# Hybrid pool/HGRN2 decoder step on 8 cores: three of four gated tiles of each group turned by VectorE in 32x32 blocks through DRAM

## The chip, the cores and the metric

The kernel is one program that runs on all 8 cores of a Trainium2 chip, in two dies of four (cores 0 to 3, 4 to 7). Each core takes one prompt sequence of 2048 tokens (with 16 learned tokens ahead of it) and 16 of the 128 sample rows; the cores exchange nothing. The metric is the device time of the slowest core, in microseconds.

## What is computed

One decoder layer and a final norm, cut to what matters here:

```python
h = _rmsnorm(x, g_mix)
u, q, f, v, og, ga, gb = split(h @ w_in)          # 512,512,512,512,512,1024,1024 columns
ya = (pooled(u) grouped-linear w_pool) * pool_scale @ w_a
fg = lb + (1 - lb) * sigmoid(f);  k = 1 - fg;  S_t = diag(fg_t) S_{t-1} + k_t outer v_t
o  = S_t^T silu(q_t)                               # 4 heads, dk = dv = 128
o  = _rmsnorm(o, g_onorm) * silu(og)               # per head, then the gate
yb = o.reshape(B, L, 512).astype(x.dtype) @ w_b
x  = x + (sigmoid(ga) * ya + sigmoid(gb) * yb) @ w_out
x  = x + square(relu(_rmsnorm(x) @ w_up)) @ w_down
y  = _rmsnorm(x, g_final)
```

The gated rows `o` come out of the recurrence with tokens on the partitions. `yb` needs them with features on the partitions, because a matmul contracts over partitions. How these rows are turned is what the change is about.

## The kernel before

**Tiling.** The 2048 tokens go in four groups g of 512, each of four tiles t of 128 tokens; k = 4g + t numbers the tiles. The first phase (to about 431 us) runs projections, recurrence, merge and output projection group by group; the second (to the end) is the MLP, 32 `up_unit` and four `down_tile` per group. Every engine has its own hand-written program, and semaphores tie them. The order of units in each engine's program is the order of the work: nothing reorders it.

**One group of the first phase on TensorE (PE).** Four f units, eight `o_unit` of the group before, four v, four u, four q units (L431 and L492; 8 matmuls of 128x512 each, or pairs of 128x272 at L428/L429 in group 0). Then `recurrence_and_a(g)`: among og and ga units each tile has an `r_a` (four transposes of k at L608, then scores A = k·q at L618/L619, in two halves of 64 key rows: 64 weight columns against 128 moving columns, and 64 against 64) and an `r_o` (L633 state update, L639 A·v, L642 q·state). `r_p` (L654) turns the gated tile `ob` with four 128x128 transposes into PSUM, and ScalarE's `obT_ev` (L1133) copies it to `obT`. `ya_unit` (L515) and, in `b_and_samples(g)`, `yb_unit` (L527) are the 4-matmul products with w_a and w_b; `yb_unit(g, 0)` waits for all four tiles of `obT`, and comes right after `gb_unit(g, 1)`.

**VectorE (DVE).** Per tile: `A_ev` (L1558, masked copy of A into `AT`, which `r_o` waits for), `norm1` (L1570), `norm2` (L1584: gate and norm, writes `ob`), `T_` (L1564), `smb` (L1551), and eight `ya_ev` (L1592) spread among them. At a group's start it runs `o_add` (L1633, frees the PSUM banks of `o_unit`), `scan`, `delta`, `k_`, `h2_turn` (L1461, a 128x1024 bf16 transpose in 32x32 blocks whose result goes through DRAM, 64 KB per DMA) and four `v_ev` (L1482).

**GpSimd (POOL)** issues all weight loads on its own DMA queue (q0): w_b, the last block of w_in and w_out during group 0, the eight blocks of w_up during group 3, each as soon as the block it overwrites has been used. **SyncE (SP)** issues all other DMAs in one program order on another queue (q1): x rows (`load_n`, `load_r`), x1 and h2 stores, sample states. A wait in that program holds back everything behind it.

**Samples.** In groups 1 and 2 `sample_kv` (DVE), `sample_cast` (ScalarE, L1162) and `sample_o` (PE, L705) update eight sample states each; the last two of eight `sample_o` run between the f units of the next group. PSUM banks of the feature units are a ring of four or eight; a unit waits until the one that had the bank before it has been read.

Of the kernel before, what the change touches and what calls it, by code (L numbers as in the profile page):

```python
# [10 lines left out]
ALU = mybir.AluOpType  # L11
# [32 lines left out]
    "pk_in", "sp_in", "wp_in", "wa_in", "wb_in", "wo_in", "gf_in", "f2_in", "st_in", "row_out", "nps_out", "nhp_out", "vs_out", "vs_in",  # L44
# [50 lines left out]
def build_program():  # L95
# [31 lines left out]
    vsd = nc.dram_tensor("vsd", [16, 512], BF16, kind="Internal").ap()  # L127
    h2t = nc.dram_tensor("h2t", [128, 65 * 256], BF16, kind="Internal").ap()

    with ExitStack() as es:  # L130
# [103 lines left out]
        obT = view(o_obT, 4 * 528, BF16).rearrange("p (c n) -> p c n", c=4)  # L234
# [12 lines left out]
        ob = [view(o_ob + 1024 * i, 512, BF16) for i in range(2)]  # L247
        xnsp = view(o_ob, 1024, BF16)
# [108 lines left out]
        def xuse(kind, g):  # L357

            n = {"N": 2 * g if g else 1, "R": 2 * g + 3 if g < 3 else 8, "D": 9 + g}[kind]
            return 16 * n  # L360

# [24 lines left out]
        def _(h):  # L386
# [131 lines left out]
            def yb_unit(g, m):  # L518
# [3 lines left out]
                if m == 0:  # L522
                    h.wait_ge(S["obT"], bti(4 * g + 3))
                    if g == 0:
                        h.wait_ge(S["foldb"], 1)
                for c in range(4):
                    i = h.matmul(ps[:, b, :], lhsT=wb[:, c, m * 128:(m + 1) * 128], rhs=obT[:, c, 0:512], start=(c == 0), stop=(c == 3))  # L527
# [11 lines left out]
            def yb_samples():  # L539
                b = 7  # L540
                h.wait_ge(S["ktT"], kti(15))
                h.wait_ge(S["obT"], bti(16))
                for m in range(8):
                    for c in range(4):
                        i = h.matmul(ps[:, b, 16 * m:16 * m + 16], lhsT=wb[:, c, m * 128:(m + 1) * 128], rhs=obT[:, c, 512:528], start=(c == 0), stop=(c == 3))
# [43 lines left out]
            def meta_keys():  # L589
                h.wait_ge(S["kt"], 4)  # L590
                for k in range(4):
                    i = h.transpose(out=psT[0:32, k, :], in_=kt[:, k, 0:32], identity=ident_b)
# [9 lines left out]
            def r_a(g, t):  # L602
# [42 lines left out]
            def r_p(k):  # L645
# [3 lines left out]
                b, free = banks.one(("obT", k), S["obT"], bti(k))  # L649
# [66 lines left out]
            def first_recurrence_and_a():  # L716
# [19 lines left out]
                r_p(0)  # L736
# [7 lines left out]
                r_p(1)  # L744
# [7 lines left out]
                r_p(2)  # L752
# [6 lines left out]
            def recurrence_and_a(g):  # L759
# [14 lines left out]
                r_p(4 * g)  # L774
# [6 lines left out]
                r_p(4 * g + 1)  # L781
# [8 lines left out]
                r_p(4 * g + 2)  # L790
# [190 lines left out]
        def _(h):  # L981
# [30 lines left out]
            def f_ev(g, m):  # L1012
# [5 lines left out]
                if g > 1:  # L1018

                    h.wait_ge(Sss[m], 32 * (g - 1))  # L1020
                if g == 0:
# [17 lines left out]
            def exps(g, m):  # L1039
# [12 lines left out]
                h.activation(out=T2[i][:, c:544], in_=T2[i][:, c:544], func=AF.Exp, scale=-1.0).then_inc(S["ex_"], 1)  # L1052

# [120 lines left out]
            def first_recurrence_and_a():  # L1174
# [19 lines left out]
                obT_ev(0)  # L1194
# [5 lines left out]
                obT_ev(1)  # L1200
# [7 lines left out]
                obT_ev(2)  # L1208
# [5 lines left out]
            def recurrence_and_a(g):  # L1214
# [18 lines left out]
                obT_ev(k)  # L1233
# [8 lines left out]
                obT_ev(k + 1)  # L1242
# [8 lines left out]
                obT_ev(k + 2)  # L1251
# [75 lines left out]
            for g in range(1, 4):  # L1327
# [19 lines left out]
                h2c(g - 1, 2)  # L1347
                exps(g, 3)
                h2c(g - 1, 3)
                for m in range(4):  # L1350
# [81 lines left out]
        def _(h):  # L1432
# [39 lines left out]
            def v_ev(g, t):  # L1472
# [6 lines left out]
                else:  # L1479
                    if g > 0:  # L1480
                        h.wait_ge(S["O_mm"], 4 * (g - 1) + t + 1)
# [90 lines left out]
            def norm2(k):  # L1572
# [3 lines left out]
                if k >= 2:  # L1576
                    h.wait_ge(S["ob_tr"], bti(k - 2))
# [848 lines left out]
```

## Time and profile before

| | us |
|---|---|
| median of 3 runs | 890.25 (890.21 to 891.85) |
| the profiled execution, its own time | 889.5 |
| its span, slowest core (core 3) | 888.0 |
| spans of the 8 cores | 885.5 to 888.0 |
| PE busy | 862.3 (97%) |
| DVE, ACT, POOL busy | 453.6, 336.1, 209.1 |

The profile is of one execution. PE busy counts overlapping matmuls as one stretch. To see what a unit costs, read the distance from its first start to the next unit's first start in the timeline: a 128x512 matmul is listed with 379 ns, but a chain of eight starts the next unit after 1.73 us. DMA shares in a windows row are the mean busy share of the core's 16 DMA engines (they can read over 1.00).

### The profile page before, as it was taken

The page shows a single profiled execution, that of the slowest core. Times are in us where ns is not written, and L with a number is a line of the kernel's source. Part 1 is how long each engine was busy: PE and PEld are TensorE (multiplying, and loading weights), DVE is VectorE, ACT ScalarE, POOL GpSimd, SP SyncE. Part 2 cuts the span into 40 slices and gives each one's busy share as a digit, 9 for nine tenths or more (in the row PEclk, how much of TensorE's full clock was granted, in tenths as well). Part 3 has the DMA queues.
Part 4 walks back from the last instruction along what each step waited for, and adds up shares of the span by engine and source line. Part 5 has one row for each costly group of instructions (what it writes and reads, how often), then busy time and mean ns, then how long its engine had stood idle before and what let it go on. Part 6 is the DMA issues. An engine that isn't in the chain of part 4 may idle for free.

```text
span 888.0 us, 14909 instructions; the slowest of 8 cores (885.5 to 888.0 us)
## 1 busy us (share of the span) xinstructions
PE 862.3 (97%) x4946; PEld 428.7 (48%) x4946; DVE 453.6 (51%) x707; ACT 336.1 (38%) x599; POOL 209.1 (24%) x285
## 2 busy tenths in 40 slices
PE   3999999999999999999999999999999999999997
PEld 2667744554445544554444444444444444444444
DVE  4787547688758878575664213442233412334232
ACT  3576455563637455431243212332123311233311
POOL 5074313455064533535100100001000010000200
PEclk9999999999999999999999999999999999999999
DMA  9999915444272525997999413001141001300001
GB/s 184 175 166 221 205 48 165 120 132 129 73 215 67 173 72 115 236 180 128 157 188 188 185 48 122 1 10 63 48 129 40 1 25 48 120 1 1 22 30 48
DMA packets 55974, 94.96 MB, mean 107 GB/s; under 512 B 3661, under 2 KB 29021, under 8 KB 55372
## 3 DMA queue, kind: packets, MB, share of 16 engines
q0 software_dynamic: 15280, 30.41, 22.8%
q1 hardware_dynamic: 40268, 63.04, 22.4%
q8 instruction: 42, 0.69, 0.3%
q10 hardware_dynamic: 352, 0.56, 0.2%
q14 instruction: 32, 0.26, 0.1%
HBM read 98.70 MB, written 26.16 MB: 141 GB/s over the span
## 4 chain that ended last, share of the span: by engine, by line
PE 86%; DVE 6%; ACT 2%; issue 2%; DMA 2%; POOL 1%; DVEq 0%; ACTq 0%; SPq 0%; POOLq 0%
PE ps L904 25%; PE ps L966 23%; PE ps L431 14%; PE ps L492 5%; PE ps L515 3%; PE ps L428 2%; PE ps L429 2%; PE ps L527 2%; PE ps L956 2%; DVE arena L1640 1%; PE ps L568 1%; PE ps L454 1%; DVE arena L1495 1%; DVE arena L1461 1%; DMA arena<-xp 1%
## 5 line engine op out<-in xcount | busy, mean ns | idle before, releaser
L904 PE MATMUL ps<-arena 128*128 128x512 bf16 x1024 | 222.0, 379 | 0.0
L966 PE MATMUL ps<-arena 128*128 128x512 bf16 x960 | 208.0, 379 | 0.0
L904 PEld LDWEIGHTS ps<-arena 128*128 128x128 bf16 x1024 | 100.0, 98 | 121.0 <-issue 0.9
L431 PE MATMUL ps<-arena 128*128 128x512 bf16 x672 | 154.5, 379 | 0.0
L966 PEld LDWEIGHTS ps<-arena 128*128 128x128 bf16 x960 | 93.8, 98 | 113.5 <-issue 0.4
L1846 DVE TENSOR_TENSOR arena<-arena 128x512 bf16<-128x512 f32 x128 | 88.1, 689 | 114.7 <-ACT arena L1368 114.7
L1368 ACT ACTIVATE arena<-ps 128x512 f32<-128x512 f32 x128 | 76.4, 597 | 143.0 <-PE ps L904 138.0
L1974 POOL TENSOR_SCALAR arena<-arena 128x1 f32<-128x1 f32 (+3 forms) x67 | 16.4, 245 | 449.5 <-ACT arena L1381 405.6
L1381 ACT ACTIVATE arena<-arena 128x1024 bf16<-128x1024 f32 (+3 forms) x35 | 36.1, 1032 | 192.9 <-DVE arena L1873 168.6
L431 PEld LDWEIGHTS ps<-arena 128*128 128x128 bf16 x672 | 64.0, 98 | 73.6 <-issue 1.3
L1873 DVE SCALAR_TENSOR_TENSOR arena<-ps,arena 128x1024 f32<-128x1024 f32 x15 | 19.3, 1284 | 119.6 <-PE ps L966 119.5
L492 PE MATMUL ps<-arena 128*128 128x512 bf16 x256 | 58.1, 379 | 2.1 <-DVE arena L1633 2.1
L2026 POOL TENSOR_TENSOR arena<-arena 128x527 f32<-128x527 f32 (+3 forms) x40 | 47.4, 1186 | 32.3 <-DVE arena L1504 16.9
L568 PE MATMUL ps<-arena 128*128 128x512 bf16 x240 | 52.5, 379 | 0.0
L1977 POOL TENSOR_TENSOR arena<-arena 128x1 f32<-128x1 f32 (+3 forms) x67 | 47.0, 702 | 10.3 <-POOL arena L1974 0.8
L1969 POOL TENSOR_TENSOR arena<-arena 128x512 bf16<-128x512 bf16 x32 | 37.1, 1163 | 48.8 <-DVE arena L1599 48.4
L428 PE MATMUL ps<-arena 128*128 128x272 bf16 x192 | 45.4, 279 | 0.6 <-DVE arena L1653 0.4
L429 PE MATMUL ps<-arena 128*128 128x272 bf16 x192 | 45.4, 279 | 0.0
L1894 DVE SCALAR_TENSOR_TENSOR arena<-arena 128x1024 f32<-128x1024 f32 (+1 forms) x16 | 20.5, 1284 | 40.9 <-POOL arena L1977 40.9
L492 PEld LDWEIGHTS ps<-arena 128*128 128x128 bf16 x256 | 24.4, 98 | 31.9 <-issue 3.5
L1965 POOL TENSOR_TENSOR arena<-arena 128x512 f32<-128x512 f32 x16 | 17.4, 1089 | 93.4 <-DVE arena L1529 72.9
L568 PEld LDWEIGHTS ps<-arena 128*128 128x128 bf16 x240 | 23.5, 98 | 28.3
(175 smaller groups left out, 937.6 us busy)
## 6 DMA issues: line engine op xcount, KB each, us to landing
arena<-xp SPq DMA_DIRECT2D x32, 512.0 KB, 5.9
arena<-w_in POOLq DMA_DIRECT2D x8, 1024.0 KB, 26.7
x1d<-arena SPq DMA_DIRECT2D x16, 512.0 KB, 5.4
arena<-w_up POOLq DMA_DIRECT2D x8, 1024.0 KB, 18.4
arena<-x1d SPq DMA_DIRECT2D x16, 512.0 KB, 4.9
y_p<-arena SPq DMA_DIRECT2D x15, 512.0 KB, 2.9
h2t<-arena SPq DMA_DIRECT2D x65, 64.0 KB, 4.0
arena<-sth SPq DMA_DIRECT2D x16, 256.0 KB, 3.6
```

Of the source, the lines that this page charges most:

```text
L428: h.matmul(ps[:, b, 0:272], lhsT=w, rhs=H[:, k, 0:272], start=(k == 0), stop=(k == 7))
L429: i = h.matmul(ps[:, b + 1, 0:272], lhsT=w, rhs=H[:, k, 272:544], start=(k == 0), stop=(k == 7))
L431: i = h.matmul(ps[:, b, :], lhsT=w, rhs=H[:, k, 0:512], start=(k == 0), stop=(k == 7))
L492: i = h.matmul(ps[:, b, :], lhsT=H[:, k, c:c + 128], rhs=W[:, k, :], start=(k == 0), stop=(k == 7))
L568: i = h.matmul(ps[0:rows, b, :], lhsT=mT[:, k, 128 * t:128 * t + rows], rhs=wo[:, k, half * 512:(half + 1) * 512], start=(k == 0), stop=(k ...
L904: i = h.matmul(ps[:, b, :], lhsT=W[:, k, c:c + 128], rhs=h2[hT_of(g)][:, 0:16, k, :], start=(k == 0), stop=(k == 7))
L966: i = h.matmul(ps[0:rows, b + half, :], lhsT=aT[:, f, 128 * t:128 * t + rows], rhs=wdn[f][:, half * 512:(half + 1) * 512], start=(f == 0), ...
L1368: h.activation(out=rt[f % 2][:, 0:512], in_=ps[:, b, :], func=AF.Relu).then_inc(S["rt"], 1)
L1846: h.tensor_tensor(out=aT[:, f, 0:512], in0=rt[f % 2][:, 0:512], in1=rt[f % 2][:, 0:512], op=ALU.mult).then_inc(S["aT"], 1)
L1969: h.tensor_tensor(out=mT[:, m, 0:512], in0=mT[:, m, 0:512], in1=t2[m % 2][:, 0:512], op=ALU.add).then_inc(S["mrg"], 1)
L1977: h.tensor_tensor(out=out, in0=a, in1=exponent, op=ALU.pow).then_inc(done, 1)
L2026: i = h.tensor_tensor(out=ptmp[j][:, lo - 16:528], in0=src[:, lo - off:544 - off], in1=src[:, lo - k - off:544 - k - off], op=ALU.add)
```

## The change

It does five things.

1. `r_p` and `obT_ev` are dropped for tiles 0, 1 and 2 of each group. `norm2` writes `ob` with its 32-column blocks in another order, a new `ob_turn` on DVE transposes it in 32x32 blocks, SP stores it to a DRAM tensor `obd` (four DMAs per tile, 32 KB each, 256 B runs) and loads it back (one DMA of 128 KB, 1 KB per partition). `yb_unit(g, 0)` now also waits for the three loads. Tile 3 still goes through PE.
2. The scores A are made by 65 and 128 weight columns against 64 moving columns each; `meta_keys` transposes 128 columns in place of 32.
3. `v_ev` of groups 1 to 3 moves from DVE to ScalarE; one `o_add` moves ahead of an `h2_turn`.
4. The two late `sample_o` come one f unit later.
5. Waits follow: `yb_ev` 0 and 1 wait until the stores have read `oblk`, which shares memory with `t2`.

```diff
@@ TensorE: r_a
-    h.matmul(pA[0:64, n, :], lhsT=kt[:, n, c:c + 64], rhs=qt[:, n, c:c + 128], start=True, stop=True)
-    i = h.matmul(pA[64:128, n, 64:128], lhsT=kt[:, n, c + 64:c + 128], rhs=qt[:, n, c + 64:c + 128], start=True, stop=True)
+    h.matmul(pA[0:65, n, 0:64], lhsT=kt[:, n, c:c + 65], rhs=qt[:, n, c:c + 64], start=True, stop=True)
+    i = h.matmul(pA[:, n, 64:128], lhsT=kt[:, n, c:c + 128], rhs=qt[:, n, c + 64:c + 128], start=True, stop=True)
@@ TensorE: yb_unit
                 if m == 0:
-                    h.wait_ge(S["obT"], bti(4 * g + 3))
+                    h.wait_ge(S["ob_in"], 48 * (g + 1))
+                    h.wait_ge(S["obT"], pti(4 * g + 3))
@@ TensorE: f units of a group
                 f_unit(g, 1)
+                f_unit(g, 2)
                 if g > 1:
                     sample_o(8 * (g - 2) + 6)
-                f_unit(g, 2)
+                f_unit(g, 3)
                 if g > 1:
                     sample_o(8 * (g - 2) + 7)
-                f_unit(g, 3)
@@ VectorE
+            def ob_turn(k):
+                g, t = k // 4, k % 4
+                h.wait_ge(S["ob"], obi(k))
+                if t == 0 and g > 0:
+                    h.wait_ge(S["mrg"], gi(g - 1, 7))
+                if t == 2:
+                    h.wait_ge(*ooi(k - 2))
+                h.transpose(out=oblk[t % 2], in_=ob[k % 2]).then_inc(S["obB"], 1)
@@ SyncE
+            def store_ob(k):
+                n = 3 * (k // 4) + k % 4
+                h.wait_ge(S["obB"], n + 1)
+                dst = obd[n].rearrange("(j r) (i n) -> i r j n", j=4, i=4)
+                for i in range(4):
+                    h.dma_start(out=dst[i], in_=oblk[k % 4 % 2][lane(i), :].rearrange("p (j n) -> p j n", j=4)).then_inc(S[f"ob_out{n % 2}"], 16)
+
+            def load_ob(k):
+                n = 3 * (k // 4) + k % 4
+                h.wait_ge(*ooi(k))
+                if k % 4 == 0:
+                    h.wait_ge(S["pooled"], ci(k // 4, 3))
+                h.dma_start(out=obT[:, 4 * (k % 4):4 * (k % 4) + 4].rearrange("p a c n -> p (a c n)"), in_=obd[n]).then_inc(S["ob_in"], 16)
```

**Where it moves instructions.** SyncE, group 0: the rows after the x loads of group 1 (L2185 before, L2222 now), up to the store of the sample pool rows (nps from stp). `load_r` is L2193 before and L2230 now, `store_ob` L2254, `load_ob` L2262. Before:

```order
L2185 DMA arena<-xp 128x1024 x4
L2282 DMA nps<-arena 16x512
L2213 DMA vsd<-arena 16x512
L2193 DMA arena<-xp 128x1024 x4
L2286 DMA nps<-stp 16x7168
```

and now:

```order
L2222 DMA arena<-xp 128x1024 x4
L2335 DMA nps<-arena 16x512
L2266 DMA vsd<-arena 16x512
L2254 DMA obd<-arena 32x4x128 x8
L2262 DMA arena<-obd 128x512
L2230 DMA arena<-xp 128x1024
L2254 DMA obd<-arena 32x4x128 x4
L2262 DMA arena<-obd 128x512
L2230 DMA arena<-xp 128x1024
L2262 DMA arena<-obd 128x512
L2230 DMA arena<-xp 128x1024 x2
L2347 DMA nps<-stp 16x7168
```

The stores of tiles 0 and 1 stand behind the four x loads; the first load back waits for the first store, and the store of tile 2 stands behind that load.

VectorE, group 1, from `norm2` of tile 0 to `norm2` of tile 1 and what follows. Before (L1584 `norm2`, L1592 `ya_ev`, L1564 `T_`, L1551 `smb`, L1570 `norm1`, L1558 `A_ev`):

```order
L1584 SCALAR_TENSOR_TENSOR arena<-ps,arena 128x128 x4
L1592 TENSOR_TENSOR arena<-ps,arena 128x512
L1564 TENSOR_TENSOR arena<-ps,arena 128x512
L1551 TENSOR_TENSOR arena<-arena 128x512
L1570 TENSOR_REDUCE arena<-arena 128x4
L1558 COPY_PREDICATED arena<-arena,ps 128x512
```

and now (in the same order L1606, L1624, then L1617 `ob_turn`, L1579, L1566, L1585, L1573):

```order
L1606 SCALAR_TENSOR_TENSOR arena<-ps,arena 128x4x32 x4
L1624 TENSOR_TENSOR arena<-ps,arena 128x512
L1617 STREAM_TRANSPOSE arena<-arena 128x512
L1579 TENSOR_TENSOR arena<-ps,arena 128x512
L1566 TENSOR_TENSOR arena<-arena 128x512
L1585 TENSOR_REDUCE arena<-arena 128x4
L1573 COPY_PREDICATED arena<-arena,ps 128x512
```

The turn stands between `ya_ev(g, 0)` and `T_`, so `A_ev` of tile 2, for which PE's `r_o` waits, comes one instruction later; the same insertion follows `ya_ev(g, 2)` and `ya_ev(g, 4)`.

## Rows read from the trace of the kernel before

**Rows 1.** The page: PE busy, and the chain that ended last by engine.

```profile
PE 862.3 (97%) x4946; PEld 428.7 (48%) x4946; DVE 453.6 (51%) x707; ACT 336.1 (38%) x599; POOL 209.1 (24%) x285
...
PE 86%; DVE 6%; ACT 2%; issue 2%; DMA 2%; POOL 1%; DVEq 0%; ACTq 0%; SPq 0%; POOLq 0%
```

**Rows 2.** Waits of PE in the whole span: us in total, times, longest.

```profile
PE ps L492 <- DVE arena L1633: 2.1, 3, 0.7
...
PE ps L705 <- ACT arena L1162: 1.1, 2, 0.6
```

**Rows 3.** Timeline of PE, group 1: start us, us, line, operation, count.

```profile
173.37 0.39 PE L654 MATMUL ps<-arena 128*128 128x128 bf16 x4
173.59 0.39 PE L608 MATMUL ps<-arena 128*128 128x128 bf16 x4
...
174.25 1.04 PE L515 MATMUL ps<-arena 128*128 128x512 bf16 x4
...
177.11 0.38 PE L639 MATMUL ps<-arena 128*128 128x128 bf16 x4
```

**Rows 4.** Timeline of DVE, group 1: A_ev of tile 2, norm2 of tile 2.

```profile
176.19 0.67 DVE L1558 CAST_PREDICATED arena<-arena,ps 128x512 bf16<-128x512 uint32 x1
...
184.93 1.13 DVE L1584 SCALAR_TENSOR_TENSOR arena<-ps,arena 128x128 bf16<-128x128 f32 x4 [1.23 <-POOL arena L1977]
```

**Rows 5.** Groups of DVE instructions by form: busy us, mean ns.

```profile
L1461 DVE STREAM_TRANSPOSE arena<-arena 128x1024 bf16<-128x1024 bf16 x16 | 19.4, 1227 | 0.0
```

**Rows 6.** Timeline of PE: the first yb_unit of groups 0, 1 and 3.

```profile
96.62 1.03 PE L527 MATMUL ps<-arena 128*128 128x512 bf16 x4
...
196.10 1.03 PE L527 MATMUL ps<-arena 128*128 128x512 bf16 x4
...
398.26 1.03 PE L527 MATMUL ps<-arena 128*128 128x512 bf16 x4
```

**Rows 7.** DMA issues at 60.91, 64.84 and 68.02 us: KB, us to landing.

```profile
arena<-xp SPq DMA_DIRECT2D x1, 512.0 KB, 13.5
...
arena<-xp SPq DMA_DIRECT2D x1, 512.0 KB, 20.2
...
vsd<-arena SPq DMA_DIRECT2D x1, 16.0 KB, 17.5
```

**Rows 8.** Windows of 10 us: busy time by engine, PE clock, DMA share, GB/s.

```profile
90.00:100.00 10.00, 10.00 (x87) 7.52 (x86) 6.77 (x11) 5.18 (x11) 2.95 (x4) 1.00 0.99 229
...
110.00:120.00 10.00, 10.00 (x60) 5.71 (x59) 2.42 (x4) 2.59 (x6) 4.60 (x4) 1.00 0.40 64
...
380.00:390.00 10.00, 10.00 (x72) 5.30 (x70) 8.02 (x17) 3.97 (x8) 3.77 (x6) 1.00 1.08 182
```

**Rows 9.** Timeline of SP: four h2 stores of group 2's third tile.

```profile
348.86 1.80 SPq L2209 DMA_DIRECT2D h2t<-arena  x4
```

**Rows 10.** DMA issues at 348.86, 350.17, 366.54 and 393.76 us: KB, us to landing.

```profile
h2t<-arena SPq DMA_DIRECT2D x1, 64.0 KB, 8.8
...
h2t<-arena SPq DMA_DIRECT2D x1, 64.0 KB, 13.6
...
arena<-xp SPq DMA_DIRECT2D x1, 512.0 KB, 18.0
...
nhp<-arena SPq DMA_DIRECT2D x1, 256.0 KB, 12.7
```

**Rows 11.** DMA issues: x load at 187.09 us, a state load at 201.26 us.

```profile
arena<-xp SPq DMA_DIRECT2D x1, 512.0 KB, 5.3
...
arena<-sth SPq DMA_DIRECT2D x1, 256.0 KB, 2.9
```

**Rows 12.** Timeline of PE at the program's start: chains of eight 128x272 matmuls.

```profile
17.24 1.97 PE L454 MATMUL ps<-arena 128*128 128x272 bf16 x8 [0.68 <-DVE arena L1446]
19.01 1.06 PE L402 MATMUL ps<-arena 128*128 128x128 bf16 x8
...
22.93 0.61 PE L402 MATMUL ps<-arena 128*128 128x128 bf16 x8
```

More of the change, by code:

```diff
@@ L247, in build_program @@
         ob = [view(o_ob + 1024 * i, 512, BF16) for i in range(2)]
+        oblk = [view(o_T3 + 2176 * i, 512, BF16) for i in range(2)]
         xnsp = view(o_ob, 1024, BF16)
@@ L360, in xuse, with pti, ooi @@
             return 16 * n
+        def pti(k):
+            return k // 4 + 1 if k < 16 else 5
+        def ooi(k):
+            n = 3 * (k // 4) + k % 4
+            return S[f"ob_out{n % 2}"], 64 * (n // 2 + 1)
         def obi(k):
@@ L591, in meta_keys @@
                 for k in range(4):
-                    i = h.transpose(out=psT[0:32, k, :], in_=kt[:, k, 0:32], identity=ident_b)
+                    i = h.transpose(out=psT[:, k, :], in_=kt[:, k, 0:128], identity=ident_b)
                 i.then_inc(S["kt_tr"], 1)
@@ L1052, in exps, with v_ev @@
                 h.activation(out=T2[i][:, c:544], in_=T2[i][:, c:544], func=AF.Exp, scale=-1.0).then_inc(S["ex_"], 1)
+            def v_ev(g, t):
+                h.wait_ge(S["v_mm"], ti(g, t))
+                h.wait_ge(S["O_mm"], 4 * (g - 1) + t + 1)
+                if g > 1 and t == 0:
+                    h.wait_ge(S["skv"], 8 * (g - 1))
+                h.activation(out=v[:, t, :], in_=ps[:, banks.home["v", g, t], :], func=AF.Copy).then_inc(S["v_"], 1)
             def u_ev(g, m):
@@ L1347, in _ @@
                 h2c(g - 1, 2)
+                v_ev(g, 0)
                 exps(g, 3)
+                v_ev(g, 1)
+                v_ev(g, 2)
                 h2c(g - 1, 3)
+                v_ev(g, 3)
                 for m in range(4):
@@ L1575, in norm2 @@
                 h.wait_ge(S["rstd"], k + 1)
[L1576 to L1577 removed]
+                if k >= 2 and t == 1:
+                    h.wait_ge(S["ob_tr"], pti(k - 2))
+                elif k >= 2:
+                    h.wait_ge(S["obB"], 3 * ((k - 2) // 4) + (k - 2) % 4 + 1)
                 if k < 16:
@@ L1675, in recurrence_and_a @@
                 ya_ev(g, 0)
+                ob_turn(k)
                 T_(k + 1)
@@ L1683, in recurrence_and_a @@
                 ya_ev(g, 2)
+                ob_turn(k + 1)
                 smb(k + 3)
@@ L1689, in recurrence_and_a @@
                 ya_ev(g, 3)
-                norm2(k + 2)
                 if g == 0:
                     sample_pool()
+                norm2(k + 2)
                 T_(k + 3)
                 ya_ev(g, 4)
+                ob_turn(k + 2)
                 if g in (1, 2):
@@ L1820, in _ @@
                 delta(g, 3)
+                o_add(g - 1, 3, 1)
                 h2_turn(g - 1, 1)
                 k_(g, 2)
-                o_add(g - 1, 3, 1)
                 k_(g, 3)
                 decay(g)
-                for t in range(4):
-                    v_ev(g, t)
                 smb(4 * g)
@@ L2283, in _ @@
             store_vs()
-            for t in range(4):
-                load_r(0, t)
+            store_ob(0)
+            store_ob(1)
+            load_ob(0)
+            load_r(0, 0)
+            store_ob(2)
+            load_ob(1)
+            load_r(0, 1)
+            load_ob(2)
+            load_r(0, 2)
+            load_r(0, 3)
             h.dma_start(out=nps[:, 0:14, :], in_=stp.rearrange("(b r) c -> b r c", r=15)[:, 1:15, :]).then_inc(S["nps_out"], 16)
```

66 lines of the change are left out of this document (40 added, 26 removed).

## The prediction

> **What bounds the kernel now.** I read the page first: PE is busy for 97% of the span and carries 86% of the chain that ended last [rows 1]. So a microsecond counts where PE's stream gets shorter or is made to wait. Then the waits of PE: apart from the start there are almost none, 2.1 us in three waits for VectorE's `o_add` (L1633) and 1.1 us in two waits of `sample_o` for ScalarE's cast [rows 2]. Then PE's timeline, where the distance between first starts is what a unit costs [rows 3]. Last the DMA: it bounds nothing now, but it is full in two places. In group 0 its share is 0.99 up to 110 us and 0.40 over the next ten, so the weights end near 114 to 115; around 385 us, in group 3, it is 1.08 [rows 8]. The change puts a round trip through DRAM ahead of `yb_unit(g, 0)` in exactly such places, so I read landings there too [rows 7, 10].
>
> **PE gets shorter.** One `r_p` takes PE from 173.37 to 173.59 [rows 3]; twelve of them go: 12 x 0.22 = 2.6 us. One `r_a` takes it from 173.59 to 174.25, 0.66 us [rows 3], though its four transposes are the same work as `r_p`, 0.22. The eight score matmuls, of 64 weight columns each, thus cost 0.44. After the change they stream 8 x 64 columns, as many as four transposes of 128: 0.22 us by that row, and at worst the 0.44 of now. I take 0.22: a tile saves 0.22 us, 16 tiles 3.5 us (bounds 0 and 3.5). The rule that bears on the worst end is in the Trainium skill, "TensorE: Matmul & The Clock Gate", section on weight-path perf modes: the fast weight load wants 128 weight columns, and four of the eight matmuls have 65. No row here shows such a load; by it the saving would lie nearer to zero.
>
> Per group that is 4 x 0.22 + 3 x 0.22 = 1.5 us, all of it ahead of `yb_unit(g, 0)`. The 0.1 us of `meta_keys` I leave out.
>
> **The starts of groups.** `v_ev` leaves VectorE and an `o_add` comes earlier, so the bank that the fourth v unit waited for is free in time: 2.1 us go [rows 2]. ScalarE takes four copies per group and loses three `obT_ev` of the same shape. The two late `sample_o` come 1.73 us later against waits of at most 0.6: 1.1 us go [rows 2]. Bounds: nothing to 3.2 us; I take 3.2.
>
> **A wait inside the recurrence.** `ob_turn` is half of a 128x1024 transpose of 1227 ns [rows 5], 0.6 us, and stands in VectorE's order before the `T_`, `smb`, `norm1` and `A_ev` of the coming tiles. `A_ev` of tile 2 ended at 176.86 and PE used it at 177.11 [rows 3, 4], with next to no slack. Now it ends 0.6 later, less the 0.2 that VectorE's source (PE's first `r_o`) is earlier, while PE arrives 3 x 0.22 + 0.22 = 0.9 us earlier. PE waits 0.9 + 0.6 - 0.2 = 1.3 us, of which I take 1.2, in each group. Later tiles have more slack.
>
> **The round trip, groups 1 and 2.** `norm2` of tile 2 started at 184.93 [rows 4]; it starts about 1.0 later. With itself 1.1, `T_` 0.6, `ya_ev` 0.6 and the turn 0.6 the block is ready at 188.8. Four DMAs take SP 1.8 us [rows 9]: 190.6. Ahead of them in the queue is an x load that landed at 187.09 + 5.3 = 192.4 [rows 11], so the store lands at about 194. A load into an idle queue takes 2.9 [rows 11]: 196.9. PE, which began the first `yb_unit` at 196.10 [rows 6], would now be there at 196.1 - 1.5 + 1.2 = 195.8, and waits 1.1 us. Per group: -1.5 + 1.2 + 1.1 = +0.8, for two groups +1.6 (bounds -3 and +6).
>
> **The round trip, group 0.** SP's queue works in order: an x load issued at 64.84 landed at 85.0, and the 16 KB of `vsd` issued at 68.02 landed right behind it, at 85.5 [rows 7]. The stores of tiles 0 and 1 are issued behind these and can't start before 85.5. A price for a store under weight loads: of four h2 stores issued in a row the first landed at 348.86 + 8.8 = 357.7, the last at 350.17 + 13.6 = 363.8 [rows 10], so 2.0 us for each 128 runs; an `ob` store is four DMAs of 128 runs too (of 256 B in place of 512): 8.2 us. The 512 runs of `nhp`, with nothing ahead of them, took 12.7 [rows 10], which agrees. An x load in such a queue: the first of four landed at 60.91 + 13.5 = 74.4, the last at 85.0 [rows 7]: 3.5 us each. A load back (128 runs): 2.0. So store 0 lands at 93.7, store 1 at 101.9; the load of tile 0, issued at 93.7, at 103.9; the x load behind it at 107.4; store 2, issued only after the first load back, at 115.6 if the weight queue is still full. It ran dry at about 115 before [rows 8] and will some 5 us sooner beside small runs, so I take 112, and 2.9 for the last load: 115.0. PE was there at 96.62 [rows 6]. **Plus 18.4 us** (1.5 us of PE's gains lie inside), bounds: +2 if stores cost what they do without weight loads, and +27 if they cost double.
>
> **Group 3.** The last x load landed at 366.54 + 18.0 = 384.5 [rows 10], and w_up keeps the engines full [rows 8]. Store 12 lands at 392.7, store 13 at 400.9, the load of 12 at 402.9, store 14 at 411.1, the last load 2.9 later, 414.0. PE was there at 398.26 [rows 6]: **plus 15.7 us** (bounds -1.5 and +27).
>
> **The clock.** At the start PE ran eight transposes in 0.85 us (19.01 to 19.86) and the same eight in 0.44 once warm [rows 12]: 1.2 GHz after an idle start, for some 4 us of dense work, then 2.4. If a wait of 15 us or more does the same, it costs about 2 us, twice: 4.0 (bounds 0 and 5). The Trainium skill ("TensorE: Matmul & The Clock Gate", part 1) calls the throttled state the default, released by activity; no row shows PE idle once warm.
>
> **Sum**, against the profiled execution's own 889.5 us: 889.5 + 18.4 + 15.7 + 1.6 - 3.2 + 4.0 = 926.0. The median of the runs is 0.75 above it, so 926.8 us. What follows group 3 is untouched; it only starts later.
>
> **Rivals.** (B) The round trip hides: small stores get past the weights, or the loads return in time. Then PE gains 2.6 + 3.5 + 3.2 = 9.3 and loses about 1.2 in each of four groups to `A_ev`: 890.3 - 9.3 + 4.8 = 885.8, faster. It decides where a store of 512 runs costs under about 2 us beside weight loads and passes the x loads. The SP row order and the two landings at 85.0 and 85.5 speak against it.
> (C) A store costs half, 4 us, since its runs carry half the bytes. Group 0: 85.5 + 4 + 4 + 2 + 3.5 + 4 + 2.9 = 105.9, +9.3. Group 3: 384.5 + 12 + 2 + 2.9 = 401.4, +3.1. With 0.8, -3.2 and 2 for the clock: 902. For it: bytes do halve. Against it: a run beside a full weight queue seems to wait for its turn, whatever its size.
> (D) Short runs cost more. If each costs twice, a store is 16.3 us while the weights last and 3.6 after: group 0 reaches 124 (+27), group 3 425 (+27), groups 1 and 2 +2.5 each: 890.3 + 27 + 27 + 5 - 3.2 + 4 = 950. The Trainium skill, "DMA: Bandwidth & Descriptors", Specifications, states this mechanism: below 512 B a DMA engine reads, modifies and writes. These runs are of 256 B, and no data run of the trace is that short.
> (E) The change doesn't do what it says: nothing in the order supports it; PE loses the twelve units.
>
> **How the numbers follow.** Forecast (A) 0.73 with 912 to 942 of its own, B 0.05, C 0.12, D 0.10. The range 900 to 946 leaves out B, some of C's lower half and most of D. Faster by over 0.2% (about what a measurement of this kernel can tell from none): 0.05; within 0.2%: 0.01; slower: 0.94.
>
> **What would show it.** In the changed profile: `yb_unit(0, 0)` near 115 and `yb_unit(3, 0)` some 16 us later against its group than now, each behind a wait for DMA from `obd`, of 15 to 20 us; waits of about 1 us in groups 1 and 2 for the same and for `A_ev`; no wait for L1633's successor in the v units; `r_a` at 0.44 us; the eight matmuls after a long wait at half rate. A store landing in under 4 us in groups 0 or 3 would prove the main term wrong, and so would a DMA share under 0.8 there.

## The result, and the profile after

The changed kernel took 918.2, 919.6 and 925.8 us, against 890.2, 890.3 and 891.9 for the kernel before on the same chip: a ratio of 1.035, 95% interval 1.031 to 1.038, slower. The forecast was 926.8. Now and then an execution of any of these programs is disturbed, with one die at a lower clock; such runs are left out here, but the median of 922.7 that the expectations below name still counts one (without it the median is 919.6). The profiled execution is the longest of the three, 925.8 us (core 7, span 924.2; the other cores 907.8 to 918.5), 36.3 us more than that of before (889.5). The page, PE busy and the chain by engine, answers to [rows 1]:

```profile
PE 867.4 (94%) x4898; PEld 429.9 (47%) x4898; DVE 455.5 (49%) x707; ACT 335.3 (36%) x599; POOL 208.4 (23%) x285
...
PE 78%; DMA 12%; issue 3%; DVE 3%; SPq 1%; POOL 1%; ACT 1%; DVEq 0%; POOLq 0%; ACTq 0%
```

DMA went from 2% of the chain to 12%. The waits of PE, against [rows 2] (L540 is `yb_unit`, L527 `ya_unit`, L443 the og, ga and gb units, L652 `r_o`; L1624 is `ya_ev`, L1573 `A_ev`):

```profile
PE ps L540 <- DMA arena<-obd: 18.5, 3, 9.3
...
PE ps L527 <- DVE arena L1624: 7.3, 1, 7.3
PE ps L443 <- DVE arena L1624: 4.2, 1, 4.2
PE ps L652 <- DVE arena L1573: 2.8, 4, 1.1
```

The wait for `o_add` is gone and that of `sample_o` fell from 1.1 to 0.3. In their place stand 18.5 us for the gated rows, and, which the prediction did not have, 11.5 us for `ya_ev`. The timeline of PE, with the waits behind the rows, shows where; it answers to [rows 6]:

```profile
95.56 1.87 PE L527 MATMUL ps<-arena 128*128 128x512 bf16 x4 [7.27 <-DVE arena L1624]
110.37 1.86 PE L540 MATMUL ps<-arena 128*128 128x512 bf16 x4 [6.90 <-DMA arena<-obd]
...
214.71 1.60 PE L540 MATMUL ps<-arena 128*128 128x512 bf16 x4 [2.30 <-DMA arena<-obd]
...
315.58 1.03 PE L540 MATMUL ps<-arena 128*128 128x512 bf16 x4
...
415.86 3.07 PE L443 MATMUL ps<-arena 128*128 128x512 bf16 x8 [4.23 <-DVE arena L1624]
...
432.30 1.87 PE L540 MATMUL ps<-arena 128*128 128x512 bf16 x4 [9.26 <-DMA arena<-obd]
```

The first `yb_unit` of groups 0, 1 and 3 stood at 96.62, 196.10 and 398.26. So group 0 brings it 13.75 us later; group 1's stretch (104.34 against 99.48) adds 4.86; groups 2 and 3 (217.59 against 202.16) add 15.43; and from there to the end of the span (491.9 against 489.7) 2.2. Together 36.2, the difference of the spans. The row at 315.58 is group 2's. These are the slowest cores, core 7 now and core 3 before; on the median core, stretch by stretch, group 0 adds 12.5 us, group 1 1.6, group 2 nothing (-0.6), group 3 12.4, and the rest 2.5.

**Who holds `ya_ev`?** The timeline of DVE, around the turn of tile 2 of groups 0 and 3:

```profile
93.53 0.71 DVE L1617 STREAM_TRANSPOSE arena<-arena 128x512 bf16<-128x512 bf16 x1 [9.12 <-DMA obd<-arena]
...
94.73 0.68 DVE L1624 TENSOR_TENSOR arena<-ps,arena 128x512 bf16<-128x512 f32 x1
```

```profile
413.83 0.71 DVE L1617 STREAM_TRANSPOSE arena<-arena 128x512 bf16<-128x512 bf16 x1 [6.21 <-DMA obd<-arena]
```

There are two block buffers for three tiles, so `ob_turn` of tile 2 waits until the store of tile 0 has landed (`wait_ge(*ooi(k - 2))`). VectorE stands still for 9.1 us, and `ya_ev`, which frees PE's banks, waits behind it.

**The stores.** DMA issues, KB and us to landing: the first (issued at 69.64) and last (71.86) transfer of store 0, the last of store 1 (78.92), the first of store 2 (94.47), and the last load of group 0 (100.69):

```profile
obd<-arena SPq DMA_DIRECT2D x1, 32.0 KB, 17.0
...
obd<-arena SPq DMA_DIRECT2D x1, 32.0 KB, 21.6
...
obd<-arena SPq DMA_DIRECT2D x1, 32.0 KB, 17.4
...
obd<-arena SPq DMA_DIRECT2D x1, 32.0 KB, 3.9
...
arena<-obd SPq DMA_DIRECT2D x1, 128.0 KB, 9.3
```

Store 0 was down at 93.4 (forecast 93.7), store 1 at 96.3 (101.9), store 2 at 100.6 (112) and the last load at 110.0 (115.0). The first of its four transfers came down at 86.7, so three more took 6.8 us, 2.3 each. Store 1 came only 2.9 us behind store 0, and its first transfer (92.2) even landed before store 0's last: from 90 us on the weight queue was running out. From 86 to 90 us it passed 300 packets and the stores' queue 298; from 92 to 94 it was 55 against 333. The first two rows below are the queues from 86 to 90 us (packets, MB, share of the engines). By 95.9 the weight queue was empty (third row, 95.9 to 98.4 us, q1 alone) and it moved nothing before 100; that let store 2 through. The last two rows are from 101 to 110 us:

```profile
q0 software_dynamic: 300, 0.60, 98.4%
q1 hardware_dynamic: 298, 0.07, 13.8%
```

```profile
q1 hardware_dynamic: 533, 0.57, 97.7%
```

```profile
q0 software_dynamic: 494, 1.01, 82.6%
q1 hardware_dynamic: 236, 0.47, 18.6%
```

The load of w_in ended at 95.8 and POOL issued the next weights, w_out, only at 98.47; before it did so at about 91.7.

**The clock.** Windows of 2 us from 110 us on, and of 10 us from 190, 210 and 430 (PE, PEld, DVE, ACT, POOL busy, PE clock, DMA share, GB/s):

```profile
110.00:112.00 2.00, 1.63 (x4) 0.58 (x5) 0.00 (x0) 0.00 (x0) 0.00 (x0) 0.50 1.04 240
...
116.00:118.00 2.00, 2.00 (x16) 1.32 (x14) 0.45 (x1) 0.70 (x2) 0.00 (x0) 0.99 1.02 123
```

```profile
190.00:200.00 10.00, 8.90 (x69) 4.95 (x68) 8.67 (x16) 5.73 (x11) 4.62 (x8) 1.00 0.44 123
...
210.00:220.00 10.00, 7.59 (x37) 3.40 (x36) 7.33 (x16) 3.12 (x6) 3.60 (x4) 0.83 0.51 150
...
430.00:440.00 10.00, 7.70 (x28) 3.00 (x29) 3.45 (x6) 0.71 (x2) 1.61 (x2) 0.66 0.17 49
```

After the wait PE runs at 1.2 GHz (0.50) up to about 116, then at 2.4.

### The profile page after: what moved, and what is told of

Its sections match the earlier page's. It is cut to its first block, busy times and chain, and to the rows that moved or that the text cites. A ratio compares the mean times of both kernels' runs of the same rounds, so it can differ in the third digit from the quotient of the medians.

```text
span 924.2 us, 14906 instructions; the slowest of 8 cores (907.8 to 924.2 us)
## 1 busy us (share of the span) xinstructions
PE 867.4 (94%) x4898; PEld 429.9 (47%) x4898; DVE 455.5 (49%) x707; ACT 335.3 (36%) x599; POOL 208.4 (23%) x285
## 4 chain that ended last, share of the span: by engine, by line
PE 78%; DMA 12%; issue 3%; DVE 3%; SPq 1%; POOL 1%; ACT 1%; DVEq 0%; POOLq 0%; ACTq 0%
PE ps L911 24%; PE ps L973 22%; PE ps L443 9%; DMA obd<-arena 6%; PE ps L581 6%; PE ps L504 5%; PE ps L540 3%; DMA arena<-obd 2%; PE ps L440 2%; DMA h2t<-arena 2%; PE ps L441 2%; PE ps L963 2%; DMA arena<-w_in 1%; PE ps L466 1%; SPq L2254 1%
## 5 line engine op out<-in xcount | busy, mean ns | idle before, releaser
L911 PE MATMUL ps<-arena 128*128 128x512 bf16 x1024 | 222.0, 379 | 0.0
L973 PE MATMUL ps<-arena 128*128 128x512 bf16 x960 | 208.0, 379 | 0.0
L443 PE MATMUL ps<-arena 128*128 128x512 bf16 x672 | 157.4, 385 | 4.4 <-DVE arena L1624 4.2
L911 PEld LDWEIGHTS ps<-arena 128*128 128x128 bf16 x1024 | 100.0, 98 | 121.0 <-issue 0.9
L973 PEld LDWEIGHTS ps<-arena 128*128 128x128 bf16 x960 | 93.9, 98 | 113.4 <-issue 0.4
L2011 POOL TENSOR_SCALAR arena<-arena 128x1 f32<-128x1 f32 (+3 forms) x67 | 15.7, 234 | 465.7 <-ACT arena L1398 406.4
L443 PEld LDWEIGHTS ps<-arena 128*128 128x128 bf16 x672 | 65.1, 99 | 80.9 <-issue 9.9
L504 PE MATMUL ps<-arena 128*128 128x512 bf16 x256 | 57.7, 379 | 0.0
L581 PE MATMUL ps<-arena 128*128 128x512 bf16 x240 | 52.4, 379 | 0.0
L540 PE MATMUL ps<-arena 128*128 128x512 bf16 x128 | 34.8, 399 | 18.5 <-DMA arena<-obd 18.5
L2014 POOL TENSOR_TENSOR arena<-arena 128x1 f32<-128x1 f32 (+3 forms) x67 | 47.1, 703 | 10.2 <-POOL arena L2011 0.8
L440 PE MATMUL ps<-arena 128*128 128x272 bf16 x192 | 47.2, 286 | 0.3 <-ACT arena L1108 0.2
L441 PE MATMUL ps<-arena 128*128 128x272 bf16 x192 | 47.0, 286 | 0.0
L1635 DVE TENSOR_TENSOR arena<-ps,arena 128x512 f32<-128x512 f32 x32 | 22.0, 688 | 46.8 <-PE ps L540 45.0
L527 PE MATMUL ps<-arena 128*128 128x512 bf16 x128 | 34.0, 389 | 7.4 <-DVE arena L1624 7.3
```

Of the source, the lines that this page charges most:

```text
L440: h.matmul(ps[:, b, 0:272], lhsT=w, rhs=H[:, k, 0:272], start=(k == 0), stop=(k == 7))
L441: i = h.matmul(ps[:, b + 1, 0:272], lhsT=w, rhs=H[:, k, 272:544], start=(k == 0), stop=(k == 7))
L443: i = h.matmul(ps[:, b, :], lhsT=w, rhs=H[:, k, 0:512], start=(k == 0), stop=(k == 7))
L504: i = h.matmul(ps[:, b, :], lhsT=H[:, k, c:c + 128], rhs=W[:, k, :], start=(k == 0), stop=(k == 7))
L581: i = h.matmul(ps[0:rows, b, :], lhsT=mT[:, k, 128 * t:128 * t + rows], rhs=wo[:, k, half * 512:(half + 1) * 512], start=(k == 0), stop=(k ...
L911: i = h.matmul(ps[:, b, :], lhsT=W[:, k, c:c + 128], rhs=h2[hT_of(g)][:, 0:16, k, :], start=(k == 0), stop=(k == 7))
```

## Experiments

**1. Without the round trip.** Everything else of the change is kept.

```diff
+                r_p(4 * g)          # and r_p(4 * g + 1), r_p(4 * g + 2), with their obT_ev on ScalarE
-                ob_turn(k)          # all twelve, with their stores and loads
-                    h.wait_ge(S["ob_in"], 48 * (g + 1))
```

> All twelve tiles are turned by TensorE again; everything else of the change stays (score matmuls of 64 columns, value copies on ScalarE, the orders). Theory A (the loss is the round trip through DRAM, the rest of the change gains): faster than before by the 16 shorter score blocks, 3.0 us as the changed kernel's trace has them (0.47 in place of 0.66 us each), 2.1 us of bank waits and 1.1 us of sample waits: 890.3 - 6.2 = 884, no wait for DMA or for A_ev over 0.3 us. Rival (the other edits cost something too, or their gains are taken back elsewhere): 888 or more.

Measured: 884.84 us (884.36 to 885.35), ratio to before 0.994 (0.993 to 0.996). It is the fastest version here, faster than the kernel before and than the changed one. So the whole loss is the round trip's: the ratios 1.035 and 0.994 lie 4.0% apart, some 36 us. The other parts of the change gain 5.0 us.

**2. The round trip in groups 1 and 2 alone.**

```diff
+GROUPS = (1, 2)                     # groups whose tiles 0 to 2 go through memory
```

> The round trip is kept in groups 1 and 2 alone, where no weights are loaded. Theory A (beside weight loads a store waits, without them it does not): group 0 and group 3 lose their long waits; what is left are waits of about 1.1 us for A_ev in each of the two groups and up to 2.4 us for the loads back, against 1.3 us gained by six turns fewer: 884 + 3 = 887, between 884 and 889. Rival (the round trip costs the same wherever it stands): a third to a half of the loss stays, 900 or more.

Measured: 887.14 us over ten runs, ratio 0.998 (0.996 to 1.000); 2.3 us above experiment 1, so 1.15 per group. That counts `r_p` among its gains: where no weights are loaded, the trip gives back what it saves on PE (3 x 0.22 per group) and 1.15 more. PE's wait for `A_ev` (below) and 0.9 us for `obd` are what one sees of it on the slowest core:

```profile
PE ps L662 <- DVE arena L1607: 2.1, 2, 1.1
```

**3. A third block buffer**, so that VectorE need not wait for store 0.

```diff
-                if t == 2:
-                    h.wait_ge(*ooi(k - 2))
-                h.transpose(out=oblk[t % 2], in_=ob[k % 2]).then_inc(S["obB"], 1)
+                h.transpose(out=oblk[t], in_=ob[k % 2]).then_inc(S["obB"], 1)
```

> A third block buffer, so that VectorE turns tile 2 without waiting for the store of tile 0. The changed kernel's trace shows waits of 7.3 and 4.2 us of TensorE for VectorE, which sat in that wait. Theory A (the queue of DMAs sets when the last load is back, VectorE's wait only lies ahead of it): the waits for VectorE go and the waits for the loads grow by as much or more (the w_out load now starts earlier and slows the store of tile 2); the time stays within 4 us of 922.7. Rival B (VectorE's wait for a free buffer is the cause): 11 us go, about 911.

Measured: 924.65 us over two runs, ratio 1.039 (1.037 to 1.041). VectorE is free, PE no longer waits for `ya_ev`, and nothing is gained: PE waits for the gated rows instead, 35.8 us in place of 18.5 + 7.3 + 4.2.

```profile
PE ps L540 <- DMA arena<-obd: 35.8, 4, 18.5
```

```profile
113.90 1.86 PE L540 MATMUL ps<-arena 128*128 128x512 bf16 x4 [18.48 <-DMA arena<-obd]
```

This is the end that the forecast had drawn: the first product of group 0 near 115, behind one wait. Here POOL issues w_out at 90.30, while w_in still has until 95.8 to go, and store 2, issued from 94.72 on, is down only at 111.3. VectorE's wait costs nothing by itself: it hides part of the trip, and it holds back the weights that would slow the rest. By the ratios the kernel without it is even 0.4% slower, but the intervals overlap.

**4. Light w_up.** Of the eight weight blocks loaded in group 3, seven bring only a sixteenth of their columns, so the MLP is computed partly with old weights.

```diff
-                h.dma_start(out=wblk[j].rearrange("p k n -> p (k n)"), in_=w_up[j], max_dma_last_dim=DESC)
+                n = 256 if j < 7 else 4096
+                h.dma_start(out=wblk[j].rearrange("p k n -> p (k n)")[:, 0:n], in_=w_up[j, :, 0:n], max_dma_last_dim=DESC)
```

> Blocks 0 to 6 of w_up are loaded to one sixteenth only, so that part of the MLP works with the old contents; all instructions stay. Theory A (stores share the engines with the weight loads): the wait of the first yb_unit of group 3 shrinks from 9.6 us to under 2, and the waits for VectorE and for x rows ahead of it go; a store of four DMAs lands within 4 us of its issue; group 3 becomes about 15 us shorter, 908. Rival C (the order of SyncE's queue and the latency of dependent DMAs make the wait, whatever else is loaded): the wait stays over 6 us.

Measured: 902.02 us, one run, 6 below what was expected. Group 3's loss is gone: from the first `yb_unit` of group 2 to that of group 3 it takes 99.6 us (the rows below), where the changed kernel takes 116.7. Group 0's loss stands (7.7 for `obd`, 5.1 for `ya_ev`).

```profile
311.25 1.02 PE L540 MATMUL ps<-arena 128*128 128x512 bf16 x4
...
410.81 1.03 PE L540 MATMUL ps<-arena 128*128 128x512 bf16 x4
```

The first transfer of store 12, with the DMA engines 0.13 busy on average from 385 to 395 us, lands after:

```profile
obd<-arena SPq DMA_DIRECT2D x1, 32.0 KB, 1.8
```

and its four land 0.39 us apart, about as SP issues them. With w_up they land 2.4 us apart (406.6 to 413.7). The same 128 runs of 256 bytes cost some six times as much beside a full weight queue.

**5 and 6. Longer runs.** The same bytes per store in the same four transfers, with 32 runs of 1 KB or 64 of 512 bytes instead of 128 of 256. The gated rows come back in another order than `yb_unit` takes them for; the amount of work is the same.

```diff
-                dst = obd[n].rearrange("(j r) (i n) -> i r j n", j=4, i=4)
-                    h.dma_start(out=dst[i], in_=oblk[k % 4 % 2][lane(i), :].rearrange("p (j n) -> p j n", j=4))
+                    h.dma_start(out=obd[n, 32 * i:32 * i + 32, :], in_=oblk[k % 4 % 2][lane(i), :])
```

> The changed kernel, in which each store of a turned tile writes runs of 1 KB instead of 256 bytes: the same 128 KB per tile in the same four transfers, but 32 runs in a transfer instead of 128. The turned blocks then lie in another order in memory than the load takes them for, so the gated rows are multiplied in the wrong order; the amount of work is unchanged. Theory A, the price goes by runs: a store beside the weight loads falls from about 8.2 us to about 2, so VectorE gets its buffer back in time and the last gated rows of groups 0 and 3 are back 10 to 12 us earlier; 922.7 goes to about 900. Theory B, the price goes by bytes and by the share that the weight loads leave: the same 128 KB takes the same time, 922.7 within 3.

> The changed kernel with stores of 512-byte runs, 64 in a transfer, between the 256 bytes of the change (128 runs) and the 1 KB of the run before (32 runs); again the gated rows come back in another order than the product takes them for, and the amount of work is unchanged. The four transfers of the store of tile 0 stood 2.3 us apart at 128 runs and about 0.8 at 32. Theory A, each run has its price and each byte its own, small one: at 64 runs they stand about 1.3 us apart, the store lands some 3 us later than with 1 KB runs, and the kernel takes 914 to 919. Theory B, runs under 512 bytes have a surcharge that 512-byte runs have not: 64 runs go at the price per byte of 1 KB runs, 0.8 to 0.9 us apart, and the kernel takes 911 to 914.

Measured: 912.9 us with 1 KB runs (1.026, 1.025 to 1.028) and 914.55 with 512 bytes (1.028, 1.026 to 1.030). The transfers of store 0 follow the number of runs, as theory A has it. First and last transfer of store 0 with 1 KB runs, issued at 69.80 and 71.83:

```profile
obd<-arena SPq DMA_DIRECT2D x1, 32.0 KB, 14.9
...
obd<-arena SPq DMA_DIRECT2D x1, 32.0 KB, 15.2
```

and with 512-byte runs, issued at 70.78 and 73.19:

```profile
obd<-arena SPq DMA_DIRECT2D x1, 32.0 KB, 12.9
...
obd<-arena SPq DMA_DIRECT2D x1, 32.0 KB, 14.4
```

The last minus the first landing, over three, gives 0.8 and 1.3 us per transfer on these cores; the medians over the eight cores are 2.12, 1.34 and 1.01 us for 128, 64 and 32 runs. That is close to a straight line, about 0.6 us plus 11.6 ns for a run. The Trainium skill ("DMA: Bandwidth & Descriptors", Specifications) has engines read, modify and write below 512 bytes. By that, 256-byte runs would stand off the line of the other two; they hardly do: from 128 to 64 runs a run saves 12 ns, from 64 to 32 it saves 10. A surcharge that would double their price is ruled out here.

Why a run costs that much, the packet counts show. A transfer of 128 runs is 144 packets (counted in experiment 4, where nothing else moves), that is one for each run and 16 more. While store 0 and the weights are both under way, the two queues pass about as many packets, whatever the size of the stores' runs: 298 against 300 in the changed kernel from 86 to 90 us, 283 against 293 with 512-byte runs and 276 against 287 with 1 KB (both from 84 to 88). So each run waits for one packet of weights, which are 2 KB in the mean. At 298 packets in 4 us, 144 take 1.9 us, near the 2.1 measured. The Trainium skill ("DMA: Bandwidth & Descriptors", section on queues, rings and completion order) says that a DMA engine takes packets from its queues in turn. The trace agrees, and the turn is a single run here.

The times differ by less than their intervals, so the total does not tell 64 runs from 32. And theory A's 900 was missed by 13 us. A 1 KB store takes 4.0 us by its spacing, not the 2 expected. With early stores VectorE is free sooner, POOL issues w_out at 92.1 instead of 98.5, and the last load of group 0, issued at 96.81, stands beside it:

```profile
arena<-obd SPq DMA_DIRECT2D x1, 128.0 KB, 8.3
```

Group 3 gains 4.5 us on the median core. Group 0 has its first `yb_unit` at 105.0 there, against 107.6; but in experiment 4, whose program is the changed kernel's up to that point, it stands at 103.2, so 2.6 us are no more than executions differ by.

**7. The queue order in group 3.** The four residual loads go behind the stores and loads of the gated rows.

```diff
-                    for t in range(4):
-                        load_r(3, t)
                     store_ob(12)
...
                     load_ob(14)
+                    for t in range(4):
+                        load_r(3, t)
```

> The changed kernel, in which the four loads of the residual rows of group 3 are issued after the three stores and three loads of the gated rows instead of ahead of them; group 0 is as in the changed kernel. Theory A, the stores of group 3 are late mostly because the residual rows stand ahead of them in the queue: the store of tile 12, issued at 394, lands near 402 instead of 413, the last load near 420 instead of 432, and the kernel takes about 912. Theory B, the weight loads alone stretch them, wherever they stand: at least 920. Rival: the residual rows, now late, hold the additions after the output projection and give the time back.

Measured: 909.4 and 910.1 us, ratio 1.023 (1.021 to 1.025). The last transfer of store 12, issued at 387.09 on core 3, takes 10.7 us and lands at 397.8; in the changed kernel, on its slowest core, the last one issued at 396.14 took 17.6 and landed at 413.7.

```profile
308.55 1.03 PE L540 MATMUL ps<-arena 128*128 128x512 bf16 x4
...
415.68 1.86 PE L540 MATMUL ps<-arena 128*128 128x512 bf16 x4 [7.27 <-DMA arena<-obd]
```

Group 3's stretch is 107.1 us on this core instead of 116.7, and 108.6 instead of 113.9 on the median core: theory A. The additions after the output projection show no new wait. Against the 99.8 us that the stretch takes in experiment 1, what stands ahead in SP's one queue is some 5 of 14 us on the median core, the weights beside it the rest. By the ratios the total gained 10.5 us, twice what this stretch gains on the median core: the time is the slowest core's, the cores differ (102.7 to 110.4 us for group 0 in the changed kernel), and so do executions (918.2 to 925.8 us). So only the 5 us of the stretch are shown to be the order's.

**8. The same in group 0**, on top of experiment 7.

```diff
             load_ob(0)
-            load_r(0, 0)
             store_ob(2)
             load_ob(1)
-            load_r(0, 1)
             load_ob(2)
-            load_r(0, 2)
-            load_r(0, 3)
+            for t in range(4):
+                load_r(0, t)
```

> The version before it with the residual rows of group 3 issued last (909 to 910), in which group 0's four residual loads are issued after its three stores and loads of gated rows too. Theory A, as in group 3, what stands ahead in the one queue of SyncE sets the trip: one or two residual loads of some 3.5 us each leave the way of the store of tile 2 and of the last load, group 0's first product comes 3 to 6 us earlier, and the kernel takes 904 to 907. Theory B, in group 0 the weights of w_out alone set the last landings, and the queue order changes nothing: within 2 of 909.7.

Measured: one run, 908.04 us: inconclusive for the time, 1.7 below experiment 7. The trace tells more. Store 2 is down at 96.3, before w_out is issued at 97.55; the last load, issued at 96.37, takes 3.4 us, and none of w_out moves before 102 us. PE reaches `yb_unit` at 102.4 without a wait for DMA; it waited for `ya_ev` before.

```profile
94.63 1.86 PE L527 MATMUL ps<-arena 128*128 128x512 bf16 x4 [4.52 <-DVE arena L1624]
...
102.36 1.03 PE L540 MATMUL ps<-arena 128*128 128x512 bf16 x4
```

So store 2, load 1 and load 2 cost almost nothing once neither residual rows nor weights are in the way. What that gains early is mostly not seen in the slowest core's time; with one run I leave it there.

**9. The scores' shape**, undone in the version of experiment 1.

```diff
-                    h.matmul(pA[0:65, n, 0:64], lhsT=kt[:, n, c:c + 65], rhs=qt[:, n, c:c + 64], start=True, stop=True)
-                    i = h.matmul(pA[:, n, 64:128], lhsT=kt[:, n, c:c + 128], rhs=qt[:, n, c + 64:c + 128], start=True, stop=True)
+                    h.matmul(pA[0:64, n, :], lhsT=kt[:, n, c:c + 64], rhs=qt[:, n, c:c + 128], start=True, stop=True)
+                    i = h.matmul(pA[64:128, n, 64:128], lhsT=kt[:, n, c + 64:c + 128], rhs=qt[:, n, c + 64:c + 128], start=True, stop=True)
```

> The version that turns every tile on TensorE (884.8), with the score products in their old shape (64 weights against 128 columns and 64 against 64) instead of 65 against 64 and 128 against 64. Theory A, the narrower products are worth what they take less time for, 0.19 us for each of 16 tiles, all of it on TensorE's path: 887.8. Rival: TensorE waits there for VectorE's masking anyway, and the time stays within 0.5 of 884.8.

Measured: 885.5 us, ratio 0.9955 (0.9942 to 0.9968) against 0.9944 (0.9929 to 0.9960) with the new shape: some 1 us, and the intervals overlap. The stretches of groups 1, 2 and 3 say the same: on the median core they are 0.2, 0.4 and 0.3 us longer with the old one. The products do take less time (0.47 us per tile in place of 0.66, next section), but VectorE takes it back. Around `r_o` of tile 2 of group 1, with the new shape (L656, then L662):

```profile
174.36 0.39 PE L656 MATMUL ps<-arena 128*128 128x128 bf16 x4
175.02 0.38 PE L662 MATMUL ps<-arena 128*128 128x128 bf16 x4 [0.28 <-DVE arena L1607]
```

and with the old one:

```profile
174.16 0.39 PE L656 MATMUL ps<-arena 128*128 128x128 bf16 x4
174.41 0.38 PE L662 MATMUL ps<-arena 128*128 128x128 bf16 x4
```

0.66 us between the two instead of 0.25: of the 0.57 that three tiles had saved by then, 0.41 is lost to the wait for `A_ev`.

**10. The values' copy back on VectorE**, in the version of experiment 1. The `o_add` that the change had moved ahead of `h2_turn` goes back too, so this tests both together.

```diff
-                v_ev(g, 0)          # and 1 to 3, on ScalarE
+                for t in range(4):
+                    v_ev(g, t)      # on VectorE, behind decay(g)
...
-                o_add(g - 1, 3, 1)
                 h2_turn(g - 1, 1)
                 k_(g, 2)
+                o_add(g - 1, 3, 1)
```

> The version that turns every tile on TensorE (884.8), with the values' copy out of PSUM given back to VectorE at its old place, behind the key products' copies. Theory A, the waits for v and for PSUM banks that the kernel before had around it come back: 2.1 us, so 886.9. Rival: VectorE has the time, and the waits went for another reason: within 0.5 of 884.8.

Measured: 886.4 us, ratio 0.9966 (0.9955 to 0.9978), 1.6 us more than experiment 1 (2.0 by the ratios), and the bank waits are back:

```profile
PE ps L513 <- DVE arena L1703: 2.6, 3, 1.0
```

## Why the prediction was right, and where it was not

- **The bound** and the main term held: the round trip is slow where weights are loaded, and only there (experiments 1, 2 and 4). Rival B (hidden, 885.8) has fallen: beside weights a store costs well over 2 us. Of rival E nothing is left.
- **The price of a store**, 8.2 us beside weights, held while the weight queue was full: the four transfers of store 0 were 2.3 us apart, 9.0 for four, the median over the cores 2.1, or 8.5; in group 3 store 13 landed 8.2 us behind store 12. It did not hold for store 1 of group 0, which landed 2.9 us behind store 0 (2.4 on the median core). The prediction had named a store in under 4 us as a sign against its main term; here the reason was that w_in ran out. VectorE's wait was not the reason, for in experiment 3 store 1 was as quick on seven of eight cores (1.7 to 3.2 us; 6.8 on the eighth). The step that failed is that the forecast took the weight queue as full, without a gap, from 85.5 to 112. Rival C (half, for half the bytes) has fallen: with the bytes kept, the price follows the number of runs. So has rival D, doubling below 512 bytes.
- **Group 0: forecast +18.4, measured +13.75** (on the median core +12.5, and in experiment 4, the same program up to there, +8.1). The second step that failed is the cost of `ob_turn`, priced at 0.6 us with no wait. With two buffers it waits for store 0, 9.1 us in group 0 and 6.2 in group 3, and blocks VectorE, PE's `ya_unit` and the issue of w_out. The late w_out left the weight queue empty from 95.8 to 100, while the forecast priced store 2 beside a full one (to 112; it landed at 100.6). The last load, priced at 2.9, took 9.3 beside w_out. With a third buffer the forecast's end came about, 18.5 us of wait and the first product at 113.9, but partly by luck: on core 7, whose first product stood at 114.5, store 1 was down at 94.7 (forecast 101.9), and the load of tile 0 behind it took 9.1 us (forecast 2.0). The wait stands in the diff; the forecast did not ask what is queued behind it.
- **Group 3: forecast +15.7**, with +0.8 for group 2 and -2.6 for the group starts 13.9; measured 15.43 for both groups, of which 1.7 is the clock after group 1's wait (below). Its first product did not wait 17 us in one piece, but 4.2 for `ya_ev` and 9.3 for `obd`. Store 14 landed 3.9 us behind store 13 (forecast 10.2), the last load took 6.2 (2.9). Experiment 7 adds that 5 of some 14 us are the place in the queue.
- **Groups 1 and 2: forecast +0.8 each.** Experiment 2 against 1 gives +1.15 per group for the trip with `r_p` gone; the forecast's terms for the same (1.2 + 1.1 - 0.66) make 1.64. In the changed kernel on core 7 group 1 waits 1.10 for `A_ev` (forecast 1.2) and 2.30 for `obd` (forecast 1.1; other cores less, since the median stretch is 101.0 us and this core's 104.3).
- **The scores: forecast 0.22 per tile, measured 0.19.** PE's timeline of the changed kernel:

```profile
188.70 0.39 PE L621 MATMUL ps<-arena 128*128 128x128 bf16 x4
...
189.17 1.03 PE L527 MATMUL ps<-arena 128*128 128x512 bf16 x4
```

  0.47 us for an `r_a`, against 0.66 [rows 3] and the forecast 0.44; so the eight products take about 0.25. By the Trainium skill ("TensorE: Matmul & The Clock Gate", section on weight-path perf modes) the fast weight load wants 128 weight columns. From that the prediction read a saving near zero as the worst end; this trace disagrees with it, 0.19 of 0.22 are there. Only about a third of the 3.0 us reaches the total (experiment 9): the forecast took the saving as PE's and the wait for `A_ev` as a separate price of `ob_turn`, but part of that wait comes from the scores being fast.
- **Group starts: forecast 3.2, bounds 0 to 3.2.** The waits for `o_add` are gone and `sample_o`'s fell by 0.8. Experiment 10 puts the part of `v_ev` and `o_add` together at 1.6 to 2.0 of 2.1.
- **The clock: forecast 2.0 twice, measured more.** From the first product of group 0 to its second it took 110.37 to 116.28, 5.9 us, and the same units (from its third to its fourth product) at full clock 3.16:

```profile
116.28 1.03 PE L540 MATMUL ps<-arena 128*128 128x512 bf16 x4
...
119.00 1.03 PE L540 MATMUL ps<-arena 128*128 128x512 bf16 x4
...
122.16 1.03 PE L540 MATMUL ps<-arena 128*128 128x512 bf16 x4
```

  That is 2.7 us after a wait of 6.9. After group 3's it was about 2.2 (the stretch to the end of the span, +2.2). The forecast had none for group 1, and there the clock fell after a wait of 2.3 us: in PE's timeline the eight 128x512 products of the gb unit take 2.46 us instead of 1.73, the yb unit and the transposes ahead of it 2.25 instead of 1.31, together 1.7 us.

```profile
216.96 2.62 PE L443 MATMUL ps<-arena 128*128 128x512 bf16 x8
219.42 0.24 PE L718 MATMUL ps<-arena 128*128 128x1 bf16 x4
```

  A wait of that length does not always do it. On core 1 of the same execution PE waited 3.07 us, and the clock stayed at 2.4 GHz (1.00 from 402 to 412 us):

```profile
407.56 1.89 PE L443 MATMUL ps<-arena 128*128 128x512 bf16 x8 [3.07 <-DVE arena L1624]
```

In sum, 4.65 us too much in group 0 stands against 2.7 too little in group 1's stretch (forecast 0.8 + 2.0 - 0.6 = 2.2, measured 4.86: clock +0.7, the wait for `obd` +1.2, the rest not assigned), 1.5 in groups 2 and 3 and 0.2 behind them. That the sum of 926.0 meets the 925.8 of the profiled execution is luck in part: misses of both signs meet, and this execution is the longest of the three, 6 us above their median.

## What to carry to other kernels

A small store beside a full weight queue costs by its runs and by what stands ahead of it in its own queue, not by its bytes. Before you route data through DRAM, ask which queues are full in that stretch, and put what is urgent ahead of what is not: here the order of the queue was worth some 5 us of one group's stretch, and leaving the trip out 36. An engine that waits for such a store holds back all that is behind it, even the DMA issues of a third engine, and can thereby speed up what it waits for: find the end of the chain before you count a wait as a cost. And a saving on the engine that bounds is kept only as far as its partner has slack.

## What the runs showed of the hardware

- A transfer of 32 KB in 256-byte runs lands every 2.1 us beside a full weight queue and every 0.4 us without one. Beside it, the spacing is about 0.6 us plus 11.6 ns for each run, from 256 bytes to 1 KB, with no step at 512.
- Where both queues have work, they pass packets one for one (298 against 300), and a run is a packet, whatever its size: a run of 256 bytes waits for one of 2 KB.
- Transfers of one queue need not land in the order of their issue: store 1's first, issued at 77.46, landed at 92.20, store 0's last, issued at 71.86, at 93.44.
- A 128 KB load that takes 3.4 us in a free stretch takes 5.0 to 9.5 beside w_out, on the eight cores of the changed kernel.
- After a wait of 2.3 us PE ran at 1.2 GHz for the next few us; after one of 3.07 us on another core it did not, nor after one of 1.10 us (`A_ev`, at 193.25), for the windows around them show 1.00.
- A product with 65 weight columns and 64 moving ones takes no longer than one with 128 and 64 (the eight of a tile take 0.25 us).
